# A two-layer mixer and expert kernel: a narrower extra expert part, one gather buffer, eleven gate-up slots, and output weights loaded in units

## The diff under test

The extra part gets 32 slots in place of 128. Its slots are gathered together with group 1 in one product of 288 columns. Its gate-up product is spread over the four column groups of the array, two eighths of the sum in each, and a product with a constant matrix adds the four; its down product and its combination use half as many columns of banks. GT has one buffer in place of two, and the space holds XTRC, an eleventh gate-up slot. In layer 1 the output weights no longer fill three slots: twelve units go through four places in slot 2, and the slots 3 and 0 take expert weights as soon as the last input chunks in them are split.

```diff
-SPILL = 128
+SPILL = CAP
...
-        GT = m.take("GT", [P, 2, KT, T])
-        PF = m.take("PF", [P, NT, 2, T], F32R)
-        PFS = m.take("PFS", [P, NT, SPILL], F32R)
+        GT = m.take("GT", [P, KT, T + SPILL])
+        XTRC = m.take("XTRC", [P, 2 * D])
+        PF = m.take("PF", [P, NT, 2 * T + P], F32R)
+        PFS = PF[:, :, 2 * T:]
+        GUP = m.take("GUP", [P, T])
...
-        GU_RING = 10
+        UNIT_SLOT = 2
+        UNIT_RING = 4
+        GU_RING = 11
...
-        GATHER_AFTER = {0: 1, 1: G, 3: 2, 5: 3}
+        GATHER_AFTER = {0: 1, 3: 2, 5: 3}
...
+            def unit_in(n):
+                c, j = OUT_UNITS[1][n]
+                _, c0, w = OUT_CHUNKS[c]
+                if n >= UNIT_RING:
+                    cc, jj = OUT_UNITS[1][n - UNIT_RING]
+                    sp.wait_ge(sem("unit_lo"), unit_no[slot_of[1, "out", cc], jj] + 1)
+                o = 768 * (n % UNIT_RING)
+                sp.dma_start(RAW[:, UNIT_SLOT, o:o + 2 * w].rearrange("p (k n) -> p k n", k=2), ...
+            def first_units_in():
+                last_in = len(CHUNKS[1]) - 1
+                sp.wait_ge(sem("unit_lo"), slot_units[slot_of[1, "in", last_in - 3]])
+                for c in range(last_in - 3, last_in + 1):
+                    i = slot_of[1, "in", c]
+                    sp.wait_ge(sem(f"landed{slot_at(i)}"), landed_value[i])
+                for n in range(UNIT_RING):
+                    unit_in(n)
...
                 def extra_in():
                     sp.wait_ge(sem("m_sq"), 6 * (l + 1))
-                    for m in range(2):
-                        load("gu_in", 2, 0, m)
+                    for j in (2, 0):
+                        for m in range(2):
+                            load("gu_in", 2, j, m)
...
+                def chunk_free(c, j, ms=range(3)):
+                    sp.wait_ge(sem("unit_lo"), slot_units[slot_of[1, "in", c]])
+                    for m in ms:
+                        load("gu_in" if m < 2 else "dn_in", 0, j, m)
+                def ring_free(n, m):
+                    c, j = OUT_UNITS[1][n]
+                    sp.wait_ge(sem("unit_lo"), unit_no[slot_of[1, "out", c], j] + 1)
+                    load("gu_in" if m < 2 else "dn_in", 0, UNIT_SLOT, m)
...
                 else:
-                    into_slot(0, 2)
-                    into_slot(2, 2)
+                    chunk_free(7, 3)
+                    chunk_free(8, 0)
+                    unit_in(4)
+                    unit_in(5)
                     into_slot(1, 0)
                     into_slot(1, 1)
                     into_slot(1, 2)
-                    into_slot(3, 2)
-                    into_slot(2, 0)
-                    into_slot(2, 1)
-                    into_slot(3, 0)
-                    into_slot(3, 1)
+                    for n in range(6, 12):
+                        unit_in(n)
+                    ring_free(9, 0)
+                    ring_free(10, 1)
+                    ring_free(11, 2)
                     into_units(0)
                     into_units(3)
-                    into_slot(0, 1)
                     down_into_units(0)
                     down_into_units(1)
                     into_units(1)
                     down_into_units(2)
-                    into_slot(0, 0)
                     down_into_units(3)
                     into_units(2)
                 extra_in()
...
+                        if g == 1 and u < 8:
+                            for n, (part, i) in enumerate((a, i) for a in (HH, HL) for i in range(NT)):
+                                last = mm(bank[:, 0:T + SPILL], part[:, i, u * P:(u + 1) * P], PF[:, i, T:2 * T + SPILL],
+                                          start=n == 0, stop=n == 3)
...
+                def spill_parts():
+                    pe.wait_ge(sem("spill_in"), 48 * (l + 1))
+                    pe.wait_ge(sem("g_ev"), gathered_before(l, 1))
+                    pe.wait_ge(sem("y_lo"), 2 * PARTS * l + 1)
+                    w = gate_up_raw(QUADS, 0).rearrange("p (m k n) -> p k m n", m=2, k=KT)
+                    for kk in range(2):
+                        for j in range(4):
+                            last = mm(PS[CAP * j:CAP * j + CAP, 2, 0:T], GT[:, 2 * j + kk, T:], w[:, 2 * j + kk],
+                                      start=kk == 0, stop=kk == 1)
+                    done(last, "gu")
+                def spill_sum(t):
+                    pe.wait_ge(sem("gu_p"), l + 1)
+                    pe.wait_ge(sem("hid"), PARTS * l + t)
+                    done(mm(PS[:, 0, T * (t % 2):T * (t % 2) + T], CT[:, C_SUM:C_SUM + P], GUP[:, :], start=True, stop=True), "gu")
...
                 for t in range(PARTS):
                     hidden_T(t)
-                    if t:
+                    if t == 2:
+                        spill_sum(t + 1)
+                    if t and t != 3:
                         combine(t - 1)
...
+                    if t == 1:
+                        spill_parts()
-                    if t + 1 < PARTS:
+                    if t + 1 < PARTS and t != 2:
                         gate_up(t + 1)
+                    if t == 3:
+                        combine(t - 1)
                     down(t)
                     if t in GATHER_AFTER:
                         gates(GATHER_AFTER[t])
-                        gather(GATHER_AFTER[t], behind=t)
+                        if GATHER_AFTER[t] == 1:
+                            gates(G)
+                        gather(GATHER_AFTER[t], range(10 if GATHER_AFTER[t] == 1 else 5), behind=t)
```

More of the change, by code:

```diff
@@ L48 @@
 C_BLK = C_LOW4 + 16
-C_END = C_BLK + 4
+C_SUM = C_BLK + 4
+C_END = C_SUM + P
 LEVELS = (1, 2, 4, 8, 16, 32, 64)
@@ L372, in program, with ring_no, in_ring, unit_landed @@
         landed_value = [16 * sum(slot_at(e) == slot_at(i) for e in range(i + 1)) for i in range(len(plan))]
-        GU_RING = 10
+        UNIT_SLOT = 2
+        UNIT_RING = 4
+        def ring_no(i, j):
+            return unit_no[i, j] - unit_no[slot_of[1, "out", OUT_UNITS[1][0][0]], OUT_UNITS[1][0][1]]
+        def in_ring(i):
+            return plan[i][:2] == (1, "out")
+        def unit_landed(n):
+            chunks = sum(slot_at(e) == n % UNIT_RING for e in range(slot_of[1, "out", 0]))
+            return 16 * (chunks + n // UNIT_RING + 1)
+        GU_RING = 11
         def gate_up_raw(q, j):
@@ L390, in gate_ups, with gathered_before, gated_before, gathered_blocks @@
         def gate_ups(l, q):
-            return (4 * QUADS + 1) * l + 4 * PLACE[q] + (4 if q < QUADS else 1) - (3 if PLACE[q] > PLACE[QUADS] else 0)
+            return (4 * QUADS + 2) * l + 4 * PLACE[q] + (4 if q <= 1 else 5 if q == 2 else 2)
         def downs(l, q):
             return (8 * QUADS + 2) * l + 8 * PLACE[q] + (8 if q < QUADS else 2) - (6 if PLACE[q] > PLACE[QUADS] else 0)
-        GATHER_AFTER = {0: 1, 1: G, 3: 2, 5: 3}
-        NTH = {g: n for n, g in enumerate([0] + list(GATHER_AFTER.values()))}
+        GATHER_AFTER = {0: 1, 3: 2, 5: 3}
+        NTH = {0: 0, 1: 1, G: 2, 2: 3, 3: 4}
+        FIRST_UNIT = {0: 0, 1: 5, 2: 15, 3: 20}
+        GATHER_UNITS = 25
+        def gathered_before(l, t):
+            return GATHER_UNITS * l + 5 + sum(10 if g == 1 else 5 for n, g in GATHER_AFTER.items() if n < t)
+        def gated_before(l, t):
+            return (G + 1) * l + 1 + sum(2 if g == 1 else 1 for n, g in GATHER_AFTER.items() if n < t)
+        def gathered_blocks(l, q):
+            g = q // 2 if q < QUADS else 1
+            return GATHER_UNITS * l + FIRST_UNIT[g] + (8 if g == 1 else 4)
+        def gathered_places(l, q):
+            return gathered_blocks(l, q) + (1 if q < QUADS else 2)
         def quad_landed(eng, kind, l, q):
@@ L475, in gate_up_in @@
                     sp.wait_ge(sem("gu"), gate_ups(l, q - 2))
-                    for e in range(4 * q + 2, min(4 * q + 6, G * E)):
+                    for e in range(4 * q + GU_RING - 8, min(4 * q + GU_RING - 4, G * E)):
                         for m in range(2):
@@ L586, in _ @@
                 chunks_in(l, "in")
-                chunks_in(l, "out")
+                if l == 0:
+                    chunks_in(l, "out")
+                else:
+                    first_units_in()
                 if stop > 2 * l + 1:
@@ L607, in unit_views @@
             w = (CHUNKS[layer] if what == "in" else OUT_CHUNKS)[c][2]
+            if in_ring(i):
+                o = 768 * (ring_no(i, j) % UNIT_RING)
+                return RAW[:, UNIT_SLOT, o:o + 2 * w], WH[:, u, 0:2 * w], WL[:, u, 0:2 * w]
             return RAW[:, s, 2 * j * w:2 * (j + 1) * w], WH[:, u, 0:2 * w], WL[:, u, 0:2 * w]
@@ L1013, in gathered @@
                 def gathered(g, units=range(5)):
-                    w = T if g < G else SPILL
                     for u in units:
-                        t = 5 * ((G + 1) * l + NTH[g]) + u
+                        t = GATHER_UNITS * l + FIRST_UNIT[g] + u
                         act.wait_ge(sem("g_ps"), t + 1)
                         src = PS[:, 2 + t % 2, :]
```

(87 more changed lines are left out.)

47 lines of the change are left out of this document (29 added, 18 removed).

## The program it belongs to

```python
for layer in range(2):                          # x: 256 tokens x 1024, float32
    h = rms_norm(x, mix_norm[layer])
    mix = even_layer_mixer(h, ...) if layer % 2 == 0 else odd_layer_mixer(h, ...)
    x = x + mix                                 # each mixer: h @ w_in, two recurrences or attention, then @ w_out
    h = rms_norm(x, moe_norm[layer])
    x = x + hierarchical_moe(h, ...)

def gated_deltanet(...):                        # in the odd layer's mixer
    sol = triangular_solve(m + eye(64), rhs)    # "the inverse" of the text below
    ...

def hierarchical_moe(h, ...):                   # 4 groups x 8 experts, hidden size 128
    # top-1 group, then top-2 experts in it: gate is zero for all others
    for grp in range(4):
        hid = silu(einsum('td,edf->tef', t, w_gate[grp])) * einsum('td,edf->tef', t, w_up[grp])
        out = out + einsum('tef,efd->td', hid * gate[:, grp], w_down[grp])
```

## The kernel as it stood

| what | value |
|---|---|
| time, median of 3 | 553.56 us (551.99 to 864.6) |
| profiled execution: its own time | 554.23 us |
| span of the profiled execution | 552.4 us |
| PE (TensorE) busy | 516.0 us, 93% |
| DVE (VectorE) busy | 285.9 us, 52% |
| ACT (ScalarE) busy | 250.8 us, 45% |
| DMA moved | 143.83 MB, mean 260 GB/s |

### Its profile

The page is one execution under the profiler, slowest core; times in us unless marked ns, Lnnn a source line. Parts: engine busy times, 40 slices in busy tenths (PEclk is TensorE's granted clock), DMA queues, the critical chain, the costliest instruction groups (busy, mean ns, idle before and its releaser), DMA issues.

```text
span 552.4 us, 11393 instructions
## 1 busy us (share of the span) xinstructions
PE 516.0 (93%) x4816; PEld 430.5 (78%) x4816; DVE 285.9 (52%) x538; ACT 250.8 (45%) x495; POOL 82.7 (15%) x101
## 2 busy tenths in 40 slices
PE   6999999998899999899999999999989989999985
PEld 5999999996667656448999999799989667665642
DVE  3669988656312211147899536678466631221113
ACT  5666578664343324145545724231537434332411
POOL 5814821100000000012000660002020000000000
PEclk9999999999999999899999999999999899999999
DMA  9992333679899999998464433000226999999993
GB/s 320 292 357 88 92 137 116 229 262 414 336 411 410 407 410 408 402 316 300 160 225 136 136 115 115 1 3 4 71 93 248 414 400 406 408 409 409 408 403 145
DMA packets 56853, 143.83 MB, mean 260 GB/s; under 512 B 4468, under 2 KB 29264, under 8 KB 56800
## 3 DMA queue, kind: packets, MB, share of 16 engines
q1 hardware_dynamic: 55648, 141.62, 68.2%
q0 software_dynamic: 976, 1.38, 1.1%
q10 hardware_dynamic: 176, 0.07, 0.1%
HBM read 142.00 MB, written 1.05 MB: 259 GB/s over the span
## 4 chain that ended last, share of the span: by engine, by line
PE 71%; DVE 12%; DMA 7%; ACT 5%; SPq 2%; issue 2%; ACTq 0%; DVEq 0%
PE PS L2184 9%; PE PS L645 7%; PE PS L647 6%; PE PS L646 6%; PE PS L2145 6%; DMA XD<-moe_w_down 6%; PE PS L2209 4%; PE PS L681 3%; PE PS L682 3%; PE PS L683 3%; PE PS L2220 2%; PE PS L2221 2%; DVE SL L1359 2%; PE PS L2307 2%; SPq L460 1%
## 5 line engine op out<-in xcount | busy, mean ns | idle before, releaser
L645 PE MATMUL PS<-WH,HTH 128*128 128x384 f32 (+2 forms) x272 | 90.7, 333 | 3.5 <-DVE WL L641 1.5
L641 DVE TENSOR_TENSOR WL<-RAW,WH 128x768 fp32r<-128x768 f32 (+2 forms) x84 | 77.3, 955 | 22.6 <-ACT WH L622 22.3
L647 PE MATMUL PS<-WH,HTL 128*128 128x384 f32 (+2 forms) x272 | 87.6, 322 | 0.0
L646 PE MATMUL PS<-WL,HTH 128*128 128x384 f32 (+2 forms) x272 | 87.5, 322 | 0.0
L1359 DVE SCALAR_TENSOR_TENSOR HID<-SIL,MW,PS 128x128 f32<-128x128 f32 x18 | 6.3, 347 | 125.1 <-ACT SIL L1035 125.1
L622 ACT ACTIVATE WH<-RAW 128x768 fp32r<-128x768 f32 (+2 forms) x84 | 63.2, 797 | 3.5 <-PE PS L647 2.1
L645 PEld LDWEIGHTS PS<-WH,HTH 128*128 128x128 f32 x272 | 51.3, 189 | 5.0 <-issue 2.2
L646 PEld LDWEIGHTS PS<-WL,HTH 128*128 128x128 f32 x272 | 51.4, 189 | 0.0
L647 PEld LDWEIGHTS PS<-WH,HTL 128*128 128x128 f32 x272 | 51.3, 188 | 0.0
L1035 ACT ACTIVATE SIL<-PS,MW 128x128 f32<-128x128 f32 x18 | 6.6, 368 | 92.8 <-PE PS L2184 82.3
L681 PE MATMUL PS<-HTH,WH 128*128 128x256 f32 x160 | 45.9, 287 | 0.4 <-DVE HTL L1359 0.4
(11 more groups left out here) (368 smaller groups left out, 1078.9 us busy)
## 6 DMA issues: line engine op xcount, KB each, us to landing
RAW<-moe_w_down SPq DMA_DIRECT2D x32, 512.0 KB, 13.9
RAW<-moe_w_gate SPq DMA_DIRECT2D x28, 512.0 KB, 7.4
RAW<-moe_w_up SPq DMA_DIRECT2D x28, 512.0 KB, 8.8
RAW<-od_w_in SPq DMA_DIRECT2D x9, 1536.0 KB, 6.7
XD<-moe_w_down SPq DMA_DIRECT2D x24, 512.0 KB, 13.8
XG<-moe_w_gate SPq DMA_DIRECT2D x24, 512.0 KB, 9.8
XG<-moe_w_up SPq DMA_DIRECT2D x24, 512.0 KB, 11.3
RAW<-ev_w_in SPq DMA_DIRECT2D x5, 1536.0 KB, 14.4
```

Source lines behind the costliest of these rows:

```text
L641: done(nc.vector.tensor_tensor(out=lo, in0=raw, in1=hi.bitcast(F32), op=ALU.subtract), "unit_lo")
L645: nc.tensor.matmul(ps, ah, bh, start=start, stop=False)
L646: nc.tensor.matmul(ps, ah, bl, start=False, stop=False)
L647: return nc.tensor.matmul(ps, al, bh, start=False, stop=stop)
```

## Measured

The kernel needs nearly the same time, 0.48% more.

The changed kernel took 556.37 us (median of 20 runs; the kernel before beside it 553.52 us). The ratio is 1.0048, with a 95% interval of 1.0025 to 1.0071: it is slower, by about 2.7 us, where 7 to 8 us less was forecast. The profiled execution of it took 560.13 us, its span 558.3 us.

The account below looks back on a forecast made before the run. Loads and TensorE were taken as almost level in both expert stages, time being won only where the transfer queue idles before the last load. The terms 2 + 3 + 2 to 3 gave 7 to 8 us less: 546 us, range 541 to 551.

Parts of the forecast that it names:

- one slot more: Layer 0, hole of 4 us at 212 GB/s during the first quad's gate-up: the eleventh slot's 1 MB goes before it, 2 us won.
- The ring: Layer 1, inverse and output projection: two slots load 3.1 MB, eight output units move back; net 1.3 MB ahead, 3 us won.
- the way to the slower side: Layer 1: last output units land late, output projection waits, expert loads behind start some 8 us later, giving 558 us.
- TensorE's shorter work: Both layers: a gather, nearly all of a gate-up and part of a down product go, 7 us a layer, becoming waiting.
- the tails: Ends of both expert stages: TensorE less behind when the last down weights land, 1 us each, perhaps 2; 2 to 3 together.

## Review

### Why the prediction was wrong

The main cause of the slower time is the order in the one load queue. The 32 experts are worked through in eight quads of four; a quad's gate-up product comes first, its down product after it. The eleventh gate-up slot lets each round of gate-up loads reach one expert further, and those loads are issued ahead of the down weights of an earlier quad. That is 1 MB, or 2.6 us at 408 GB/s, in front of every down load, in both layers. With nothing changed but this order, so that the extra expert goes behind the down loads, the kernel went from 1.0048 of the kernel before (1.0025 to 1.0071) to 0.9969 (0.9936 to 1.0002). With the output weights back in whole chunks the same edit took it from 1.0099 (1.0063 to 1.0135) to 0.9949 (0.9916 to 0.9981). So of the 7 to 8 us that were forecast about 2 us arrived, and the order, which the forecast had at nothing, cost some 4 us.

- The step that failed first: that one slot more is worth what it loads early, 2 us in layer 0, and costs nothing. The first half was right. The 4 us of layer 0 in which the queue had run at 212 GB/s now ran at 380 GB/s, and with the order put right eleven slots moved 0.8 MB more there than ten. The cost was overlooked, since the prediction counted the bytes that the queue could move and not which load a product waits for. The queue ran at 408 to 410 GB/s, so the 1 MB that was issued early made what stood behind it late, and the down weights stood behind it. In layer 1 the third quad's down product waited 7.9 us for them and started 53.9 us after the router's logits; with the order put right it was 4.5 us and 50.5 us. The same lag is there at the sixth quad's down product, the last that waits for weights (100.0 against 96.5 us), and at the end: the stage took 118.8 us, against 115.1 us before and 115.6 us with the order put right. The queue itself was done at nearly the same time in all three.

The Trainium skill, "DMA: Bandwidth & Descriptors", section "Queues, rings and completion order", says that each of the DMA engines takes its descriptors in ring order. The trace agrees: a down load of the third quad, issued at 471.18 us, landed 15.9 us later with the DMA engines moving 408 to 410 GB/s all the while, which is 6.5 MB for a load of 0.5 MB.

- The ring, in which layer 1's output weights pass through four places as twelve units, was put at 1.3 MB of expert weights ahead, or 3 us. It was worth nothing that can be seen. With the order put right, the kernel with the ring had 0.9969 and the one without it 0.9949, and their layer 1 stages took 115.6 and 116.0 us. In the order of the changed kernel it was 1.0048 with the ring and 1.0099 without; the two intervals just meet, and nothing in the profiles explains that difference. Two slots did load 3.1 MB, and before the inverse, earlier than forecast. But eight units, 2.6 MB, moved behind the inverse, and the loads into the split buffers started 2.4 us later against the logits. The sum, from 380 to 430 us and with the order put right: with the ring 90 x 20 + 118 x 20 + 234 x 5 + 354 x 5 = 7.1 MB, less 2.6 MB of units, plus the 3.1 MB, is 7.6 MB of expert weights; without it 68 x 20 + 91 x 20 + 405 x 10 = 7.2 MB and 0.5 MB from earlier, 7.7 MB. Here are the kernel after's queue and its ScalarE (idle before, and what ended it) at the ring's last units:

```profile
420.69 1.30 SPq L495 DMA_DIRECT2D RAW<-od_w_out  x2
422.82 0.34 SPq L516 DMA_DIRECT2D RAW<-moe_w_gate  x1
424.89 0.34 SPq L516 DMA_DIRECT2D RAW<-moe_w_up  x1
427.34 0.33 SPq L518 DMA_DIRECT2D RAW<-moe_w_down  x1
427.77 0.37 SPq L516 DMA_DIRECT2D XG<-moe_w_gate  x1
```

```profile
423.35 0.73 ACT L697 ACTIVATE WH<-RAW,PT 128x512 fp32r<-128x512 f32 x1 [1.89 <-DMA RAW<-od_w_out]
425.80 0.72 ACT L697 ACTIVATE WH<-RAW,PT 128x512 fp32r<-128x512 f32 x1 [1.72 <-DMA RAW<-od_w_out]
```

Units 10 and 11 are issued late, the split waits 3.6 us for them, and every expert load behind them in program order waits too. The prediction had named this as the way to the slower side: late units, and expert loads some 8 us late behind them. It happened, at 2.4 us and not 8, and by the sum above it used up the ring's own gain; it is not what made the kernel slower, since putting the chunks back made it no faster (1.0099).

- TensorE's shorter work was put at 7 us a layer and rightly said to turn into waiting, but 2 to 3 us were added for the tails, where TensorE was to be less behind. With only the narrow part and the one gather buffer left the ratio was 0.9992 (0.9958 to 1.0026): nothing. In layer 1 the sixth quad's down product then started 96.3 us after the logits, and 96.0 us in the kernel before, since in both it waits for its weights: TensorE waited 8.6 us in all for down weights, where it had waited 3.5 us. Behind it nothing was saved: 19.5 us to the first store, 19.1 us before. The 7 us were also too many, since the joint gather takes 5.5 us where group 1's took 4.28, so that 2.5 us of the 3.80 went.

- The idle TensorE lost its clock, which the prediction did not weigh. From 482 to 484 us, in the wait of 7.9 us, the granted clock was 0.50, the lower level of 1.2 GHz, and the down product after it took 3.64 us where one at the full clock took 1.90 us. The Trainium skill, "TensorE: Matmul & The Clock Gate", section "Part 1: The HAM clock gate", has the same two levels and says that activity releases the throttle; the trace agrees, with TensorE at work again from 487 us, 0.90 on average from 490 to 500 us and 1.00 from 500 us on. But with the waits filled by products of no use the clock stayed at 1.00 and the kernel came from 1.0048 to 1.0026 (0.9991 to 1.0062) only, inside the intervals. And with the order put right the same down product still took 3.64 us, while layer 1 was 3.2 us shorter. The clock may hold a part of the loss, 1.2 us by the medians; that part is not shown.

What stays open: the order is worth 4 us with the ring and 7.2 us without it in the medians, where the profiles of layer 1 show 3.2 and 2.0 us. In layer 0 the third quad's down product starts 2.0 and 2.1 us earlier with the order put right, but the stages differ by 3.6 and 0.7 us, and two profiles of the same program by 3.5 us. Part of that lies ahead of the experts: in the first 10 us from the logits the granted clock was 0.66 in the kernel after and 1.00 in the kernel before, and the first gather starts 11.4 and 10.3 us after the logits. A further expert moved behind the down loads gave 1.0010 (0.9981 to 1.0039), no gain: the sixth quad's weights came earlier, and the seventh quad's down product waited 1.6 us in their place. Whether another order does better was not tried.

### What to carry to other kernels

Where one queue carries all loads and is saturated, as here, a deeper prefetch for one stream delays every other stream behind it, even if the bytes are done no later. Before a buffer is added, write down the order of issue with it and ask which load the next product waits for; that load goes first. And bytes moved ahead of an idle stretch count only against the bytes that the same change moves behind it.

### What the runs showed of the hardware

Issuing a load of 0.5 MB took about 0.43 us for most loads and about 1.08 us for others (513.68 and 518.93 us in the queue of the kernel after). Of those in that stretch, the ones that took 0.43 us landed 7 to 14 us after their issue, and the ones that took 1.08 us 13 to 16 us after it, so the longer issue goes with more loads waiting; that the queue was full is a reading of this and was not tested. An order was thus fixed some 7 to 16 us before the data were there.

TensorE's clock did not fall in waits alone: in the profile with two experts moved behind the down loads it was at 0.50, the lower level, from 320 to 330 us, with TensorE busy all the while. What brought it down there is not known.
